# A Hymba-style decoder step on one core: loads and splits moved one stage ahead, tile order and norms rewritten at three stage borders

## The chip, the cores and the metric

The kernel runs on 1 core of one Trainium2 chip. The metric is the device time of one execution in microseconds (us); three executions give a median. One further execution was taken by the hardware profiler, and all rows below come from that one.

## What is computed

One layer over 512 prompt tokens and 8 x 4 sample tokens, 544 rows of width 1024 in float32:

```python
h  = x @ w_in                                  # queries, keys, values, delta-net inputs, gates
A  = sliding-window attention of h ; B = gated DeltaNet of h  (4 heads, state 128 x 128 for each of 8 samples)
x1 = LN(alpha*x  + concat(A, B) @ w_o)
x2 = LN(alpha*x1 + CrossAttn(x1, memory K/V))  # 4 heads over 256 memory tokens, then @ w_co
q  = x2 @ w_pq[h]            for 8 heads h      # PEER: scores = q . keys1, q . keys2, top 16 of each
hid = gelu(x2 . expert_u[e]) ; ffn = sum(gate * hid * expert_v[e])   over the experts picked
x3 = LN(alpha*x2 + ffn)
```

The delta-net states, the window's keys and values and the memory keys and values are outputs too.

## The kernel before

The kernel is written by hand as a sequence of stages: project, window, delta, cross, scores, hidden, combine. Each stage is a block with one instruction list per engine (PE the matrix engine, DVE the vector engine, ACT the scalar engine, POOL, and SP, which issues the DMAs), and semaphores order the lists against each other. At the end of a stage all engines meet in a barrier, so nothing of the next stage starts, its first DMA included, before the last instruction of the last engine and whatever SP waits for.

Tokens come in five tiles: 0 to 3 with 128 prompt tokens each, and tile 4 with the 32 sample tokens. Every float32 product is done in three passes (`passes3`, lines 196 to 198): each operand is split into a high part, which ACT makes by a rounding copy, and a low part, which DVE makes by a subtraction, and PE adds high by high, low by high and high by low. So before PE can use a loaded weight, three steps stand: the DMA, the ACT copy, the DVE subtraction.

*delta* ends with a scan over four chunks; each updates one head's state of all 8 samples (`s_s`, line 1383). SP stores the prompt state and, as one DMA after the fourth head, all sample states, and waits for both (`stored`, lines 1041 to 1045).

*cross* begins with loads of `w_o` in four parts of 1 MB, while PE transposes the mixed rows in nine half-tile groups (`MIX_TURNS`, line 1642), ACT and DVE keep the high and low parts of each (lines 1832 and 1958), then ACT and DVE split the four parts of `w_o`, and PE multiplies, first tiles 0 and 1, part by part. At its end `project2(n)` multiplies a tile by `w_co` in 48 matmuls, `residual2` and `ln2.finish` on DVE (lines 2064 and 1455 to 1460) norm it, `turn_x2` transposes it (line 207) and ACT copies it to `xt`. `LayerNorm.finish` makes three passes over a 1024-wide row after the reciprocal of the deviation.

*scores* loads `w_pq` head by head and the two key tables, transposes the keys (line 2122), splits `xt` into high and low (lines 2160 and 2190), splits each head's weights (lines 2168 and 2194), and runs 96 matmuls of 272 columns per head.

*hidden* goes over the 128 blocks of 128 experts, two to one DMA of `peer_u` (line 2351): `turn` transposes block n+1 (line 2410), ACT and DVE split it (lines 2485 and 2549), and `hidden` multiplies block n (lines 2419 to 2424). In the same time DVE does the top-16 search, and later the gate one-hots and the dot products of gathered expert rows.

## Time and profile before

| what | value |
|---|---|
| three runs | 2246.72 us median (2246.63 to 2255.86) |
| profiled execution, its own time | 2246.95 us |
| its span in the profile | 2245.0 us |
| granted PE clock, mean of the span | 0.968 of full |
| PE busy | 2101.1 us, 94% of the span |
| DVE busy | 1646.7 us, 73% |
| ACT busy | 773.6 us, 34% |
| delta ends, cross begins | 483.2 us, 491.7 us |
| cross ends, scores begins | 797.6 us, 798.9 us |
| scores ends, hidden begins | 927.5 us, 928.3 us |

Times in rows are microseconds from the start of the span. An engine that is 94% busy has 144 us in which it does nothing, and those are what the rows are read for: a number in brackets at a row's end is how long the engine stood idle before it and which instruction released it.

### The profile page before, as it was taken

The numbers are of one execution on the slowest core, as the hardware profiler recorded it, in microseconds if no ns is written. First come the engines' busy times: TensorE is split into PE (matmuls) and PEld (weight loads), VectorE is DVE, ScalarE is ACT, GpSimd is POOL, SyncE is SP. The second block draws the span as 40 slices with busy tenths as digits, with TensorE's granted clock in tenths as the row PEclk, the third lists the DMA queues.
The fourth block names the chain that finished last, engine by engine and source line by source line (L and its number), as shares of the span: only waits on it lengthen the run. The fifth ranks groups of instructions, "written<-read, shape, count | busy, mean of one in ns | idle before, by whom it ended". The sixth has DMA issues, their size and how long they took to land. (4 is left out here: it accounts for less than half of the span.)

```text
span 2245.0 us, 33848 instructions
## 1 busy us (share of the span) xinstructions
PE 2101.1 (94%) x12934; PEld 1901.1 (85%) x12934; DVE 1646.7 (73%) x3051; ACT 773.6 (34%) x1237; POOL 557.0 (25%) x354
## 2 busy tenths in 40 slices
PE   8997878969999969899999999999989999999998
PEld 8997877857965669899999999999987778787776
DVE  6634756656244342489999979999988889898898
ACT  4334332231232032123224444444443333333332
POOL 0000023000000000012211205555536556565530
PEclk9998888989999979999999999999999999999999
DMA  4223210033244040258766748898899999999993
GB/s 161 95 76 118 64 52 1 1 129 120 78 166 150 1 134 20 87 197 285 244 232 220 269 146 307 338 336 336 335 340 380 388 386 388 388 381 387 385 371 129
DMA packets 223167, 483.74 MB, mean 215 GB/s; under 512 B 11967, under 2 KB 137151, under 8 KB 221398
## 3 DMA queue, kind: packets, MB, share of 16 engines
q1 hardware_dynamic: 176982, 314.56, 39.6%
q0 software_dynamic: 46080, 167.79, 20.5%
q8 instruction: 65, 1.06, 0.2%
q14 instruction: 40, 0.33, 0.0%
HBM read 423.29 MB, written 58.36 MB: 215 GB/s over the span
## 5 line engine op out<-in xcount | busy, mean ns | idle before, releaser
L2815 PE MATMUL ps<-v_high_low,gated_high_low 128*128 128x512 f32 x2304 | 532.3, 391 | 24.6 <-ACT gated_high_low L2883 21.0
L2815 PEld LDWEIGHTS ps<-v_high_low,gated_high_low 128*128 128x128 f32 x2304 | 431.5, 188 | 125.1 <-ACT v_high_low L2881 24.0
L2419 PE MATMUL ps<-x_high_low,u_high_low 128*128 128x384 f32 x1024 | 356.0, 348 | 0.0
L2420 PE MATMUL ps<-x_high_low,u_high_low 128*128 128x384 f32 x1024 | 345.3, 337 | 0.0
L2536 POOL DMA_INDIRECT scores<-peer_u,kept x64 | 94.0, 1468 | 810.5 <-DVE kept L2656 633.5
L2907 POOL DMA_INDIRECT outputs<-peer_v,kept x138 | 247.2, 1791 | 180.1 <-DVE kept L2924 147.4
L2424 PE MATMUL ps<-x_high_low,u_high_low 128*128 128x384 f32 x1024 | 204.7, 341 | 0.0
L2494 ACT ACTIVATE kept<-ps 128x384 f32<-128x384 f32 x128 | 62.9, 491 | 405.6 <-PE ps L2424 402.4
L2420 PEld LDWEIGHTS ps<-x_high_low,u_high_low 128*128 128x128 f32 x1024 | 193.1, 189 | 0.0
L2419 PEld LDWEIGHTS ps<-x_high_low,u_high_low 128*128 128x128 f32 x1024 | 192.9, 188 | 0.0
L2987 DVE TENSOR_TENSOR v_high_low<-raw_v,v_high_low 128x1024 fp32r<-128x1024 f32 x120 | 146.2, 1218 | 51.9 <-ACT v_high_low L2881 51.9
L2549 DVE TENSOR_TENSOR u_high_low<-ps,u_high_low 128x1024 fp32r<-128x1024 f32 x128 | 156.1, 1219 | 35.3 <-ACT u_high_low L2485 34.6
L2424 PEld LDWEIGHTS ps<-x_high_low,u_high_low 128*128 128x128 f32 x1024 | 178.4, 188 | 0.0
L2924 DVE SCALAR_TENSOR_TENSOR kept<-outputs,kept 128x1024 f32<-128x1024 f32 x136 | 174.0, 1279 | 5.1 <-DMA outputs<-peer_v,kept 1.2
L2881 ACT CAST v_high_low<-raw_v 128x1024 fp32r<-128x1024 f32 x120 | 125.8, 1048 | 102.7 <-DMA raw_v<-peer_v 102.2
L2485 ACT CAST u_high_low<-ps 128x1024 fp32r<-128x1024 f32 x128 | 134.0, 1047 | 44.7 <-PE ps L2410 41.4
L2883 ACT CAST gated_high_low<-outputs 128x384 fp32r<-128x384 f32 x128 | 65.7, 513 | 240.7 <-DVE outputs L2981 237.4
L2410 PE MATMUL ps<-kept,experts 128*128 128x128 f32 x1024 | 134.3, 275 | 8.9 <-DMA experts<-peer_u 8.9
L2536 POOL DMA_INDIRECT experts<-peer_u,kept x64 | 93.1, 1455 | 151.0 <-DVE experts L2557 143.9
L2410 PEld LDWEIGHTS ps<-kept,experts 128*128 128x128 f32 x1024 | 119.6, 142 | 12.1 <-DMA experts<-peer_u 9.0
L2505 ACT COPY scores<-ps 128x512 f32<-128x512 f32 x96 | 97.9, 1135 | 0.0
L1397 POOL TENSOR_TENSOR layer<-layer 128x512 f32<-128x512 f32 (+1 forms) x10 | 11.1, 1124 | 310.5 <-PE ps L1071 310.5
(441 smaller groups left out, 4272.2 us busy)
## 6 DMA issues: line engine op xcount, KB each, us to landing
experts<-peer_u SPq DMA_DIRECT2D x64, 1024.0 KB
raw_v<-peer_v SPq DMA_DIRECT2D x60, 1024.0 KB
hidden<-kept SPq DMA_DIRECT2D x64, 384.0 KB, 3.4
gates<-scores SPq DMA_DIRECT2D x12, 2048.0 KB
first_hidden<-hidden SPq DMA_DIRECT2D x16, 768.0 KB
outputs<-gates SPq DMA_DIRECT2D x16, 768.0 KB
outputs<-hidden SPq DMA_DIRECT2D x16, 768.0 KB
first_gates<-gates SPq DMA_DIRECT2D x15, 768.0 KB
```

Source lines behind the costliest of these rows:

```text
L2410: ins = pe.transpose(bank(c, 4 * b, D)[:, P * k:P * k + P], u[:, slot, b, P * k:P * k + P], ident)
L2419: pe.matmul(o, utr[:, b, HI, k], xr[:, HI, k, 0:DN], start=(k == 0), stop=False)
L2420: pe.matmul(o, utr[:, b, HI, k], xr[:, LO, k, 0:DN], start=False, stop=False)
L2424: ins = pe.matmul(o, utr[:, b, LO, k], xr[:, HI, k, 0:DN], start=False, stop=(k == KD - 1))
L2485: act.copy(utr[:, b, HI], bank(c, 4 * b, D).rearrange("p (k a) -> p k a", k=KD)).then_inc(ut_kept, 1)
L2536: pool.indirect_dma_start(out=ring[i], out_offset=None, in_=d.peer_u[0], in_offset=bass.IndirectOffsetOnAxis(ap=ids[:, no:no + 1], axis=0) ...
L2549: v.tensor_tensor(utr[:, n % 2, LO], bank(c, 4 * (n % 2), D).rearrange("p (k a) -> p k a", k=KD), plain(utr[:, n % 2, HI]), ALU.subtract). ...
L2815: ins = pe.matmul(bank(c, 2 * t + h), gr[:, slot, x, DN * b + P * t:DN * b + P * t + P], vr[:, slot, y, D * b + 512 * h:D * b + 512 * h + ...
L2881: act.copy(vr[:, slot, HI, D * b:D * b + D], raw).then_inc(v_hi, 1)
L2907: pool.indirect_dma_start(out=ring[i], out_offset=None, in_=d.peer_v[0], in_offset=bass.IndirectOffsetOnAxis(ap=ids[:, no:no + 1], axis=0) ...
L2924: ins = v.scalar_tensor_tensor(into, row, g, into, ALU.mult, ALU.add)
L2987: v.tensor_tensor(vr[:, slot, LO, D * b:D * b + D], raw, plain(vr[:, slot, HI, D * b:D * b + D]), ALU.subtract).then_inc(v_lo, 1)
```

## The change

At the border from delta to cross: SP stores each head's sample state as soon as it is updated, and does not wait at the end of the stage; the wait moves to the head of cross, on SP and DVE. The first part of `w_o` is loaded in delta, after its uw products, and ACT rounds it in the scan's second chunk. DVE makes its low part after the fourth half-tile group; PE starts the product when five low parts stand, after the ninth group, which now shares bank 4. `mem_v` is loaded later, and some buffers move.

At the border from cross to scores: the tiles are taken in the order 0, 1, 2, 4, 3; the transposed x2 is kept as high and low parts (new function `low_x2`); the first head's `w_pq` and the keys are loaded when the sample values are used, and split between tiles. In scores the first head reads these directly, and the other heads read copies in `xr`. `LayerNorm.finish` takes two passes, the first without the deviation.

At the border from scores to hidden: the first two expert blocks are loaded in scores (`first_u`); hidden begins with the load of the next two, and the copies of the sample rows wait for two blocks to be transposed.

The order of the instructions on SP at the border from delta to cross, before (names are the tensors written and read, with their shapes):

```order
L1041 DMA dn_state_prompt<-layer 128x4x128
L1043 DMA dn_state_sample<-layer 128x32x128
L1035 UNCONDITIONAL_BRANCH
L1582 UNCONDITIONAL_BRANCH
L1585 DMA layer<-w_o 128x2x1024 x4
L1586 DMA layer<-mem_k_prompt 128x2x1024
```

and of the change:

```order
L1042 DMA layer<-w_o 128x2x1024
L1046 DMA dn_state_sample<-layer 128x8x128 x3
L1051 DMA dn_state_prompt<-layer 128x4x128
L1046 DMA dn_state_sample<-layer 128x8x128
L1036 UNCONDITIONAL_BRANCH
L1603 UNCONDITIONAL_BRANCH
L1607 DMA layer<-w_o 128x2x1024 x3
L1608 DMA layer<-mem_k_prompt 128x2x1024
```

The two branches are the stage's end and the next stage's start. One load of `w_o` and three quarters of the sample states have moved ahead.

DVE at the start of cross, before (`x_low` is the low part of a half tile, `w_o_low` that of a part of `w_o`):

```order
L1949 UNCONDITIONAL_BRANCH
L1962 TENSOR_TENSOR x_low<-layer,x_high 128x4x32
L1958 TENSOR_TENSOR x_low<-ps,x_high 128x4x128 x8
L1958 TENSOR_TENSOR x_low<-ps,x_high 128x4x32
L1967 TENSOR_TENSOR w_o_low_4829<-layer,w_o_high_4825 128x2048
```

and of the change:

```order
L1980 UNCONDITIONAL_BRANCH
L1994 TENSOR_TENSOR x_low<-layer,x_high 128x4x32
L1989 TENSOR_TENSOR x_low<-ps,x_high 128x4x128 x4
L1999 TENSOR_TENSOR w_o_low_4837<-layer,w_o_high_3294 128x2048
L1989 TENSOR_TENSOR x_low<-ps,x_high 128x4x128 x4
L1989 TENSOR_TENSOR x_low<-ps,x_high 128x4x32
L2002 TENSOR_TENSOR w_o_low_4838<-layer,w_o_high_4841 128x2048
```

The first low part of `w_o` moved from behind nine half tiles to behind four.

DVE at the end of cross, before, from the sample tile's residual on (`kept` holds the rows):

```order
L2064 SCALAR_TENSOR_TENSOR kept<-kept,ps 32x512 x2
L1440 BN_STATS layer<-kept 32x6 x2
L1442 BN_AGGR layer<-layer 32x2
L1443 TENSOR_SCALAR layer<-layer 32x1
L1455 RECIPROCAL layer<-layer 128x1
L1456 TENSOR_SCALAR kept<-kept,layer 128x1024
L1459 TENSOR_TENSOR kept<-kept,layer 128x1024
L1460 TENSOR_TENSOR kept<-kept,layer 128x1024
L1455 RECIPROCAL layer<-layer 32x1
L1456 TENSOR_SCALAR kept<-kept,layer 32x1024
L1459 TENSOR_TENSOR kept<-kept,layer 32x1024
L1460 TENSOR_TENSOR kept<-kept,layer 32x1024
```

and of the change, from the last residual on, which is now that of tile 3:

```order
L2099 SCALAR_TENSOR_TENSOR kept<-kept,ps 128x512 x2
L1452 BN_STATS layer<-kept 128x6 x2
L1454 BN_AGGR layer<-layer 128x2
L1455 TENSOR_SCALAR layer<-layer 128x1
L1468 SCALAR_TENSOR_TENSOR kept<-kept,layer 128x1024
L1470 RECIPROCAL layer<-layer 128x1
L1471 SCALAR_TENSOR_TENSOR kept<-kept,layer 128x1024
L2115 TENSOR_TENSOR x_low_turned<-ps,x_high_turned 128x4x128 x2
L2115 TENSOR_TENSOR x_low_turned<-ps,x_high_turned 128x4x32 x2
L2115 TENSOR_TENSOR x_low_turned<-ps,x_high_turned 128x4x128 x2
```

One norm of two passes stands behind the last residual where two norms of three passes stood, and behind it come the low parts of three tiles.

The diff, cut to its core:

```diff
@@ -1037,11 +1038,18 @@
         def _(sp):
             sp.dma_start(ng, d.dn_norm_g[0].partition_broadcast(P)).then_inc(gain_in, 16)
             sp.dma_start(s_s[:].rearrange("p b h v -> p (b h) v"), d.state_dn[0].rearrange("b h k v -> k (b h) v")).then_inc(states_in, 16)
+            sp.wait_ge(uw, NT)
+            sp.dma_start(w_o0, d.w_o[0].rearrange("(k p) c -> p k c", p=P)[:, 0:2]).then_inc(c.wo_in0, 16)
+
+            def store_states(h):
+                sp.wait_ge(s_new_s, h + 1)
+                sp.dma_start(d.dn_state_sample[0, :, h].rearrange("b k v -> k b v"), s_s[:, :, h]).then_inc(c.states_stored, 16)
+
+            for h in range(3):
+                store_states(h)
             sp.wait_ge(s_new, 4)
-            sp.dma_start(d.dn_state_prompt[0, 0].rearrange("h k v -> k h v"), s_p).then_inc(stored, 16)
-            sp.wait_ge(s_new_s, 4)
-            sp.dma_start(d.dn_state_sample[0].rearrange("b h k v -> k (b h) v"), s_s[:].rearrange("p b h v -> p (b h) v")).then_inc(stored, 16)
-            sp.wait_ge(stored, 32)
+            sp.dma_start(d.dn_state_prompt[0, 0].rearrange("h k v -> k h v"), s_p).then_inc(c.states_stored, 16)
+            store_states(3)
 
         @block.tensor
...
                 o = mix[0:SAMP, 4, 512 + P * n:640 + P * n]
                 act.copy(o, bank(c, 1, 512, SAMP)[:, P * n:P * n + P]).then_inc(o_out_s, 1)
+                if n == 1:
+                    act.wait_ge(c.wo_in0, 16)
+                    act.copy(c.w_oh0, w_o0).then_inc(c.wo_hi0, 1)
                 act.wait_ge(o_out_s, n + 1)
                 c.act_step.on(act)(act.activation(sq_s, o, ACT.Square, accum_out=ms[0:SAMP, 4, n:n + 1]))
...
         x, mv = self.xa[0:r, n], self.mean_var[0:r, n]
-        v.wait_ge(self.std_set, n + 1)
+        if self.place[n] == 0:
+            v.wait_ge(self.gb_in, 32)
+        step(v.scalar_tensor_tensor(x, x, mv[:, 0:1], self.gb[0:r, 0:D], ALU.subtract, ALU.mult))
+        v.wait_ge(self.std_set, self.place[n] + 1)
         step(v.reciprocal(mv[:, 1:2], mv[:, 1:2]))
-        step(v.tensor_scalar(x, x, mv[:, 0:1], mv[:, 1:2], ALU.subtract, ALU.mult))
-        if n == 0:
-            v.wait_ge(self.gb_in, 32)
-        step(v.tensor_tensor(x, x, self.gb[0:r, 0:D], ALU.mult))
-        v.tensor_tensor(x, x, self.gb[0:r, D:2 * D], ALU.add).then_inc(self.normed, 1)
...
+        v.scalar_tensor_tensor(x, x, mv[:, 1:2], self.gb[0:r, D:2 * D], ALU.mult, ALU.add).then_inc(self.normed, 1)
 
...
+TILE_ORDER = [0, 1, 2, 4, 3]
...
+    place = {n: i for i, n in enumerate(TILE_ORDER)}
...
+    def turn_bank(j):
+
+        return j if j < 8 else 4
...
-            for i in range(4):
+            sp.wait_ge(c.states_stored, 80)
+            for i in range(1, 4):
                 sp.dma_start(w_o[i], d.w_o[0].rearrange(rows, p=P)[:, 2 * i:2 * i + 2]).then_inc(wo_in[i], 16)
             sp.dma_start(mk, d.mem_k_prompt[0, 0].rearrange("(m p) h c -> p m (h c)", p=P)).then_inc(mk_in, 16)
...
                 load_values(b)
+            sp.wait_ge(v_used, NB)
+            sp.dma_start(wp_raw, d.w_pq[0, :, 0].rearrange("(k p) c -> p k c", p=P)).then_inc(wp_in, 16)
+            sp.dma_start(c.keys[:, 0], d.peer_keys1[0]).then_inc(c.keys_in, 16)
+            sp.dma_start(c.keys[:, 1], d.peer_keys2[0]).then_inc(c.keys_in, 16)
...
                 if j == 8:
-                    pe.wait_ge(x_lo, 2)
+                    pe.wait_ge(x_lo, 6)
                 for i in range(4):
                     k = 4 * h + i
-                    ins = pe.transpose(bank(c, j % 8)[:, r * i:r * i + r], mix[0:r, n, P * k:P * k + P], ident[0:r, 0:r])
+                    ins = pe.transpose(bank(c, turn_bank(j))[:, r * i:r * i + r], mix[0:r, n, P * k:P * k + P], ident[0:r, 0:r])
                 ins.then_inc(mix_turned, 1)
...
 
-            pe.wait_ge(x_lo, NM + 1)
+            pe.wait_ge(x_lo, 5)
             for p in range(4):
...
-                if n >= 2:
-                    pe.wait_ge(resid2, 2 * (n - 1))
+                if place[n] >= 2:
+                    pe.wait_ge(resid2, 2 * (place[n] - 1))
                 for h in range(2):
                     passes3(pe, bank(c, out2_bank(n, h), 512, ROWS[n]),
...
             pe.wait_ge(o_lo, KD + 1)
             turn_x2(0)
+            project2(4)
+            turn_x2(1)
             project2(3)
-            turn_x2(1)
-            project2(4)
-            for n in range(2, NT):
+            for n in (2, 4, 3):
                 turn_x2(n)
 
...
             ln2.root(act, 1)
+            act.wait_ge(wp_in, 16)
+            act.copy(wp_high, wp_raw).then_inc(wp_hi, 1)
             ln2.root(act, 2)
             keep_x2(0)
+            ln2.root(act, 4)
+            for n in (1, 2, 4):
+                keep_x2(n)
             ln2.root(act, 3)
-            keep_x2(1)
-            ln2.root(act, 4)
-            for n in range(2, NT):
-                keep_x2(n)
+            keep_x2(3)
 
...
 
+            v.wait_ge(c.states_stored, 80)
             v.wait_ge(x_hi, 1)
             v.tensor_tensor(xl[:, 0:4, SEQ:TOK], sample_mix, plain(xh[:, 0:4, SEQ:TOK]), ALU.subtract).then_inc(x_lo, 1)
             for j, (n, h) in enumerate(MIX_TURNS):
-                low_turned(j + 1, h, n, j % 8)
-            for p in range(4):
-                v.wait_ge(wo_hi, p + 1)
+                low_turned(j + 1, h, n, turn_bank(j))
+                if j == 3:
+                    v.wait_ge(c.wo_hi0, 1)
+                    v.tensor_tensor(w_ol[0], w_o[0], plain(w_oh[0]), ALU.subtract).then_inc(wo_lo, 1)
+            for p in range(1, 4):
+                v.wait_ge(wo_hi, p)
                 v.tensor_tensor(w_ol[p], w_o[p], plain(w_oh[p]), ALU.subtract).then_inc(wo_lo, 1)
 
...
-            for n in range(2, NT):
-                residual2(n)
-                if n > 2:
-                    ln2.finish(v, step, n - 1)
-            ln2.finish(v, step, NT - 1)
+
+            def low_x2(n):
+                r, cols = ROWS[n], tile_cols(n)
+                for h in range(2):
+                    v.wait_ge(x2_out, 2 * place[n] + h + 1)
+                    v.tensor_tensor(x2l[:, 4 * h:4 * h + 4, cols], bank(c, x2_bank(n, h), 4 * r).rearrange("p (k t) -> p k t", k=4),
+                                    plain(x2h[:, 4 * h:4 * h + 4, cols]), ALU.subtract).then_inc(x2_lo, 1)
+
+            residual2(2)
+            ln2.finish(v, step, 2)
+            low_x2(0)
+            v.wait_ge(wp_hi, 1)
+            v.tensor_tensor(wp_low, wp_raw, plain(wp_high), ALU.subtract).then_inc(c.wp_lo, 1)
+            residual2(4)
+            ln2.finish(v, step, 4)
+            low_x2(1)
+            residual2(3)
+            ln2.finish(v, step, 3)
+            for n in (2, 4, 3):
+                low_x2(n)
 
...
         def _(sp):
-            for h in range(PH):
-                if h >= 4:
-                    sp.wait_ge(w_lo, h - 3)
+            for h in range(1, PH):
+                if h >= 5:
+                    sp.wait_ge(w_lo, h - 4)
                 sp.dma_start(w[:, h % 4], d.w_pq[0, :, h].rearrange("(k p) c -> p k c", p=P)).then_inc(w_in[h % 4], 16)
-                if h == 0:
-                    sp.dma_start(key[:, 0], d.peer_keys1[0]).then_inc(key_in, 16)
-                    sp.dma_start(key[:, 1], d.peer_keys2[0]).then_inc(key_in, 16)
+            sp.dma_start(c.first_u, d.peer_u[0].rearrange("(b a) d -> a b d", a=P)[:, 0:2]).then_inc(c.first_u_in, 16)
 
...
             def queries(h):
-                pe.wait_ge(w_lo, h + 1)
+                if h:
+                    pe.wait_ge(w_lo, h)
+                    pe.wait_ge(x_hi, KD)
+                    pe.wait_ge(x_lo, KD)
+                else:
+                    pe.wait_ge(c.wp_lo, 1)
+                ws = [wr[:, h % 2, x] for x in (HI, LO)] if h else c.wp0
+                xs = [xr[:, x] for x in (HI, LO)] if h else c.x2
                 for i in range(4):
                     g = 4 * h + i
                     ch, half = i // 2, i % 2
                     if g >= 4:
                         pe.wait_ge(q_out, g - 3)
                     cols = slice(HALF * half, HALF * half + HALF)
-                    ins = passes3(pe, bank(c, i, HALF), [[wr[:, h % 2, x, k, NK * ch:NK * ch + NK] for x in (HI, LO)] for k in range(KD)],
-                                  [[xr[:, x, k, cols] for x in (HI, LO)] for k in range(KD)])
+                    ins = passes3(pe, bank(c, i, HALF), [[x[:, k, NK * ch:NK * ch + NK] for x in ws] for k in range(KD)],
+                                  [[x[:, k, cols] for x in xs] for k in range(KD)])
                     ins.then_inc(q_done, 1)
 
...
         def _(act):
-            for k in range(KD):
-                act.copy(xr[:, HI, k], xt[:, k]).then_inc(x_hi, 1)
             act.wait_ge(keys_turned, 1)
             act.copy(keyt[:], bank(c, 7, 2 * NK).rearrange("p (i k) -> p i k", i=2)).then_inc(keys_out, 1)
 
             def split(h):
-                act.wait_ge(w_in[h % 4], 16 * (h // 4 + 1))
+                act.wait_ge(w_in[h % 4], 16 * (h // 4 + (h % 4 > 0)))
                 if h >= 2:
                     act.wait_ge(q_done, 4 * h - 4)
                 act.copy(wr[:, h % 2, HI], w[:, h % 4]).then_inc(w_hi, 1)
 
-            split(0)
+            for k in range(KD):
+                act.copy(xr[:, HI, k], x2h[:, k]).then_inc(x_hi, 1)
             for h in range(PH):
                 if h + 1 < PH:
...
             for k in range(KD):
-                v.wait_ge(x_hi, k + 1)
-                v.tensor_tensor(xr[:, LO, k], xt[:, k], plain(xr[:, HI, k]), ALU.subtract).then_inc(x_lo, 1)
+                v.tensor_copy(xr[:, LO, k], x2l[:, k]).then_inc(x_lo, 1)
 
             def split(h):
-                v.wait_ge(w_hi, h + 1)
+                v.wait_ge(w_hi, h)
                 v.tensor_tensor(wr[:, h % 2, LO], w[:, h % 4], plain(wr[:, h % 2, HI]), ALU.subtract).then_inc(w_lo, 1)
 
-            split(0)
             split(1)
+            v.wait_ge(x_lo, KD)
             for h in range(PH):
...
             def load(q, slot):
+                if isinstance(q, int) and q == 0:
+                    return
                 after(sp, turned, q * UG - UG)
                 sp.dma_start(u[:, slot], u_rows[:, bass.ds(q * UG, UG)]).then_inc(u_in[slot], 16)
...
-                    if not isinstance(q, int) or q + 1 < NQ:
+                    if not isinstance(q, int) or 0 < q and q + 1 < NQ:
                         load(q + 1, 1 - slot)
...
-            load(0, 0)
+            load(1, 1)
+            sp.wait_ge(turned, UG)
             for i in range(QUADS):
...
-                    ins = pe.transpose(bank(c, 4 * b, D)[:, P * k:P * k + P], u[:, slot, b, P * k:P * k + P], ident)
+                    block_u = c.first_u[:, b] if isinstance(n, int) and n < UG else u[:, slot, b]
+                    ins = pe.transpose(bank(c, 4 * b, D)[:, P * k:P * k + P], block_u[:, P * k:P * k + P], ident)
                 ins.then_inc(turned, 1)
...
                 elif not isinstance(q, int) or q + 1 < NQ:
-                    pe.wait_ge(u_in[1 - slot], loads(q + 1, 1 - slot))
+                    pe.wait_ge(u_in[1 - slot], loads(q + 1, 1 - slot) - 16 * slot)
                     turn(n + 1, 1 - slot, 0)
...
```

## Rows read from the trace of the kernel before

**Rows 1.** The page, busy time of an engine and its instructions.

```profile
PE 2101.1 (94%) x12934; PEld 1901.1 (85%) x12934; DVE 1646.7 (73%) x3051; ACT 773.6 (34%) x1237; POOL 557.0 (25%) x354
```

**Rows 2.** Waits of PE over the whole span: us in total, times, longest.

```profile
PE ps L2815 <- ACT gated_high_low L2883: 21.0, 11, 8.0
```

**Rows 3.** Timeline at the end of delta: start, duration, engine, line, operation.

```profile
480.98 0.37 SPq L1043 DMA_DIRECT2D dn_state_sample<-layer  x1
...
482.90 0.28 DVE L1356 TENSOR_TENSOR layer<-layer 32x128 f32<-32x128 f32 x1
```

**Rows 4.** DMA issues: KB of one, median us from issue to landing.

```profile
dn_state_sample<-layer SPq DMA_DIRECT2D x1, 2048.0 KB, 8.6
```

**Rows 5.** Timeline at the start of cross.

```profile
491.72 6.44 PE L1642 MATMUL ps<-kept,layer 128*128 128x128 f32 x36 [12.16 <-PEq L3033]
...
493.46 0.69 DVE L1958 TENSOR_TENSOR x_low<-ps,x_high 128x512 fp32r<-128x512 f32 x1 [1.15 <-ACT x_high L1832]
...
496.87 2.78 DVE L1958 TENSOR_TENSOR x_low<-ps,x_high 128x512 fp32r<-128x512 f32 x5 [0.16 <-ACT x_high L1832]
...
500.51 8.90 DVE L1967 TENSOR_TENSOR w_o_low<-layer,w_o_high 128x2048 fp32r<-128x2048 f32 x4 [0.86 <-ACT w_o_high L1839]
...
502.95 0.76 PE L196 MATMUL ps<-w_o_high,x_high 128*128 128x512 f32 x1 [4.80 <-DVE w_o_low L1967]
...
504.30 1.90 ACT L1839 CAST w_o_high<-layer 128x2048 fp32r<-128x2048 f32 x1 [0.23 <-DMA layer<-w_o]
```

**Rows 6.** Timeline at the end of cross.

```profile
786.70 1.03 PE L207 MATMUL ps<-kept 128*128 128x128 f32 x8
...
787.61 1.27 DVE L1440 BATCH_NORM_STATS2 layer<-kept 32x6 f32<-32x512 f32 x2
...
792.78 1.97 PE L207 MATMUL ps<-kept 128*128 128x128 f32 x8 [5.05 <-DVE kept L1460]
...
796.91 0.64 ACT L1465 COPY kept<-ps 128x128 f32<-128x128 f32 x2 [1.53 <-PE ps L207]
```

**Rows 7.** Timeline at the start of scores.

```profile
798.87 4.47 ACT L2160 CAST x_high_low<-kept 128x544 fp32r<-128x544 f32 x8 [1.33 <-PEq L3033]
...
806.21 3.88 ACT L2168 CAST w_pq_high_low<-queries 128x2048 fp32r<-128x2048 f32 x2
...
805.22 0.69 PE L2122 MATMUL ps<-kept,queries 128*128 128x128 f32 x2 [7.98 <-DMA queries<-peer_keys]
810.58 0.56 PE L196 MATMUL ps<-x_high_low,w_pq_high_low 128*128 128x272 f32 x1 [4.68 <-DVE w_pq_high_low L2194]
```

**Rows 8.** Timeline at the end of scores and the start of hidden.

```profile
928.28 0.37 SPq L2351 DMA_DIRECT2D experts<-peer_u  x1
...
928.33 2.80 DVE L2580 MAX8 experts<-scores 128x8 f32<-128x128 f32 x14 [0.88 <-PEq L3033]
...
935.69 3.68 PE L2410 MATMUL ps<-kept,experts 128*128 128x128 f32 x16 [8.86 <-DMA experts<-peer_u]
...
943.91 1.03 PE L2410 MATMUL ps<-kept,experts 128*128 128x128 f32 x8
```

**Rows 9.** Windows: length, busy (x) of PE, PEld, DVE, ACT, POOL, PE clock, DMA.

```profile
498.20:502.90 4.70, 0.00 (x0) 0.00 (x0) 3.84 (x6) 4.70 (x5) 0.00 (x0) 0.70 1.03 417
...
623.00:624.90 1.90, 0.00 (x0) 0.00 (x0) 1.87 (x2) 1.85 (x8) 0.00 (x0) 1.00 0.37 65
...
926.90:935.60 8.70, 0.00 (x0) 0.00 (x0) 3.35 (x16) 0.00 (x0) 0.00 (x0) 0.69 0.71 199
```

**Rows 10.** Windows of the hidden stage: its search part and its gate part.

```profile
945.00:1331.00 386.00, 385.70 (x2433) 382.78 (x2432) 355.24 (x1236) 134.04 (x171) 60.38 (x64) 1.00 0.66 229
1331.00:1663.00 332.00, 332.00 (x2316) 331.65 (x2315) 331.04 (x383) 158.55 (x193) 171.08 (x94) 1.00 0.87 322
```

**Rows 11.** DVE groups of the page, and of 738 to 798 us.

```profile
L2924 DVE SCALAR_TENSOR_TENSOR kept<-outputs,kept 128x1024 f32<-128x1024 f32 x136 | 174.0, 1279 | 5.1 <-DMA outputs<-peer_v,kept 1.2
...
L2064 DVE SCALAR_TENSOR_TENSOR kept<-kept,ps 128x512 f32<-128x512 f32 (+1 forms) x8 | 5.5, 683 | 23.7 <-PE ps L198 23.6
```

81 lines of the change are left out of this document (47 added, 34 removed).

## The prediction

> **What bounds the kernel now.** I read the page first. PE is busy 2101.1 us of 2245.0 [rows 1], so an edit can pay only where PE stands idle, 144 us in all, or by giving PE less to do; this change gives it the same products. So I went to the waits of PE. The largest group is 21.0 us in the combine stage [rows 2], which the diff doesn't touch. Next come five single stops at the three stage borders that it does touch, and the timeline shows each with its releaser: 12.16 us before the first transposes of cross and 4.80 us before its first product [rows 5], 5.05 us before a transpose at the end of cross [rows 6], 7.98 and 4.68 us at the start of scores [rows 7], 8.86 us at the start of hidden [rows 8]. Together they are 43.5 us, 1.9% of the time. The question is how much of each the change can close before the next thing is late.
>
> The sum is made against the profiled execution's own 2246.95 us, which lies 0.2 us above the median of the three runs.
>
> **Border 1, the barrier.** DVE's last work of delta ends at 482.90 + 0.28 = 483.2, but SP issued the 2048 KB store of the sample states at 480.98 [rows 3] and waits for it: 8.6 us [rows 4], to 489.6. Cross begins at 491.72 [rows 5], 2.1 us later. The change takes SP's wait out, so the barrier follows DVE. Its price I read at the other borders: ACT's last copy of cross ends at 796.91 + 0.64 = 797.55 [rows 6] and ACT starts scores at 798.87, 1.3 us later [rows 7]. Cross then begins at 483.2 + 1.3 = 484.5, a gain of 7.2; with 2.1 for the barrier it is 6.4. The wait moves to DVE and SP at the head of cross. Behind it stand all of DVE's low parts, for which PE waits, and three loads of w_o. Only the last head's quarter is still under way: 8.6 / 4 = 2.2 us, landed at 483.2 by size, at 489.6 if its time doesn't shrink with size. DVE's first low part of a transposed tile starts 1.7 us after the stage's start [rows 5], here 486.2, so the bounds are a loss of 0 and of 3.4. I take 0, since the time of a 2 MB store is mostly bytes. The four extra issues on SP take 0.37 us each [rows 3] and stand between waits.
>
> **Border 1, the first product.** Before, it starts at 502.95, 11.2 us into the stage, behind nine low parts and the first low part of w_o. Low parts start 3.41 / 4 = 0.85 us apart (493.46 to 496.87, four steps) and one of w_o takes 8.90 / 4 = 2.2 us [rows 5]. In the new order four low parts end at 1.7 + 3 x 0.85 + 0.7 = 5.0 us, w_o's at 7.2, the fifth at 7.9; PE then makes the ninth group, four of the 36 transposes, some 0.5 us, and starts at 8.4. Gain 2.8. The ACT copy for this part, 1.9 us, moves into delta, where ACT has the time (34% busy over the span) [rows 1]; if it were exposed it would cost those 1.9. The later parts are not late: four loads landed by 504.30, 12.6 us after the stage's start, so three need 9.5, and ACT wants the third only after nine copies and two casts, past 12. One part is 24 of PE's matmuls, over 5 us, against 2.2 for DVE's next low part.
>
> **Border 2, the end of cross.** The last product ends at 786.70 in both orders (the same work, another tile order). From there, with today's durations: DVE's statistics begin 0.9 later and take 1.3 [rows 6], plus 0.4 for the two small steps; then two passes at 1.28 [rows 11] with the reciprocal between, 2.7. The last norm stands at 5.3 us. Then PE's wait for tile 2's first low half, 0.7; tile 3's two half transposes at the low clock, 1.97 / 2 = 1.0 each [rows 6], a copy of 0.6 and a low part of 0.7: 9.3 us, to 796.0, and 1.3 for the barrier gives 797.3. Before it is 798.9. Gain 1.6. The new work before the last product (low parts of tiles 0 and 1, four at 0.7, and w_pq's at 2.2) lies in the 23.6 us for which DVE waits on PE there [rows 11]; without that cover it would cost 5.0.
>
> **Border 2, the start of scores.** PE's first product comes 810.58 - 798.87 = 11.7 us into the stage, held first by the keys' DMA and then by ACT's x copies, its w_pq cast and DVE's low part [rows 7]. All four stand ready in the new order, and only the key transposes, 0.7 us, are left. Gain 11.0. The same splitting work still has to be done, but for head 1: ACT's 4.5 us of copies and 3.88 / 2 = 1.9 for a cast, DVE's 2.2, ends at some 9.5 us, or at 11.5 if w_pq's load needs as long as the 7.4 us from issue to PE's start seen for a 1 MB load in hidden [rows 8]. Eight heads take PE from 810.58 to hidden's start at 928.28 [rows 7, 8], 14.7 us each, scores included. Head 1's products follow directly on head 0's 96, before head 0's scores, so I put head 0 alone at 12 us, an estimate, and head 1 is wanted at 0.7 + 12 = 12.7. That covers it by 1 to 3 us, and I cost it at nothing; each us that it is later than that costs 1 us.
>
> **Border 3.** Hidden begins at 928.28 and PE waits until 935.69 for the first two blocks [rows 8]. They are loaded in scores after the last weights, on a queue with nothing else to do. Gain 7.4 in the start. PE's next need is block 2, at 943.91, 8.2 us after its start. The clock matters here: in the 8.70 us gap it averages 0.69, so it fell to the lower level inside it, as in the 4.7 us gap in cross, but in a gap of 1.9 us it stayed at 1.00 [rows 9]. The new gap is that of the barrier, about 1.4 us, so I take the upper level, which saves about 1.9 us: sixteen transposes in 2.1 instead of 3.68, and the first few products. But block 2 is now loaded only at 928.3 and lands 5 to 7.4 us later, PE wants it after 6.3, and part of the 1.9 is lost. I take 8.8 for this border, between 7.4 and 9.3.
>
> The Trainium skill, "TensorE: Matmul & The Clock Gate", section "Part 1: The HAM clock gate", has the lower clock as the state into which an engine falls back once it has idled, not at once. By that rule a short border keeps the upper level and the gain here is 8.8; a clock that fell at every border would leave 7.4. The two gaps that fell and the one that didn't [rows 9] agree with it.
>
> **Can hidden use it?** In its search part DVE is busy 355 of 386 us, so it has 31 us to give, and its first wait ends with PE's start, since its first 14 searches take 2.8 us [rows 8, 10]. In the gate part DVE is busy 331.04 of 332 and PE 332.00 [rows 10]: they run in step, with PE the one that never waits. Both shift together. The later stages start at barriers and shift whole.
>
> **Sum.** 7.2 + 2.8 + 1.6 + 11.0 + 8.8 = 31.4 us. 2246.95 - 31.4 = 2215.5 us, 1.4% faster. The norms' shorter passes in the first norm fall into DVE's slack and count for nothing.
>
> **The rivals.**
>
> *All borders close* (chance 0.77): 2215.5; its own range, from the bounds above (0.8 and 3.4 at border 1, 1.4 and 0.5 at border 3, and 1 or 2 us for the clock at the first product), is 2210 to 2222.
>
> *Hidden gives its part back* (0.10): DVE, 95 to 100% busy, is the bound where PE comes earlier, or block 2 comes late. For it: 331.04 of 332. Against it: the 31 us of slack ahead. Time 2215.5 + 8.8 = 2224.
>
> *Scores' start is only half closed* (0.06): head 1's high and low parts or its load are late by 5 us or so. Then 2220 to 2226. For it: copies for all of x now stand in front of head 1's cast.
>
> *No change* (0.04): the waits come back one by one downstream, over 20 us of them.
>
> *Slower* (0.03): in the gate part, 48 blocks in 332 us, DVE waits for gathered rows, whose DMAs now meet other traffic. Two dot products stand in each block of 6.9 us, and DVE has 0.02 us to spare in it. A wait of 31.4 / 48 = 0.65 us in every block takes the whole gain; 0.9 us gives 2258. The trace has nearly no such wait now.
>
> **How the numbers follow.** The range has to leave out 2 in 10: 2209 to 2225 takes in the first three cases and leaves out the last two and the tails. A difference of 0.5%, 11 us, is about what a measurement of this kernel tells from none (the three runs spread over 9). Faster than 2235.5: 0.93; same 0.04; slower 0.03.
>
> **What would show it.** In the changed profile: cross starts near 484.5, its first product 8.4 us later; scores starts 10.6 us after cross's last product (12.2 before), and its first product 0.7 after that; hidden's first transposes start with the stage at clock 1.0, and PE waits little for block 2. The gate part still takes 332 us. The prediction is wrong if DVE's or SP's wait for the stored states lasts past 1.7 us into cross, if PE waits for head 1 in scores, or if the time from hidden's barrier to its end shrinks by less than 7 us.

## The result and the profile after

| what | before | change |
|---|---|---|
| executions, median | 2247.03 us (2246.63 to 2255.86, 4) | 2228.3 us (2226.44 to 2229.36, 4) |
| ratio to before | | 0.9906, interval 0.9881 to 0.9932 |
| profiled execution, its own time | 2246.95 us | 2228.68 us |
| its span | 2245.0 us | 2226.6 us |

The change is 0.94% faster. It was forecast at 2215.5 us with a range of 2209 to 2225, so the sign is right and the size is not: 18.7 us in place of 31.4, and outside the range by 3 us. The page of the change begins:

```profile
span 2226.6 us, 33908 instructions
PE 2109.9 (95%) x12934; PEld 1910.4 (86%) x12934; DVE 1641.7 (74%) x3051; ACT 773.2 (35%) x1237; POOL 569.1 (26%) x354
```

PE does the same 12934 matmuls, but is busy 8.8 us longer than in [rows 1]. Matmuls that take longer are the first hint: waits at a border can't do that, the clock can.

**Where the time went.** PE makes the same number of matmuls in both kernels, so the n-th of one trace can be set against the n-th of the other wherever the order is the same. How far the change is ahead (+) or behind (-), in us:

| at this place | before | change | ahead |
|---|---|---|---|
| project, 101st matmul | 26.16 | 27.83 | -1.68 |
| window, products of the 7th unit of attention | 264.15 | 266.64 | -2.49 |
| window, 19th dense product after the 8th | 275.10 | 284.92 | -9.82 |
| delta, near its end | 476.32 | 485.70 | -9.38 |
| cross, 3501st matmul (w_o's products) | 544.38 | 544.27 | +0.12 |
| cross, w_co's products | 742.38 | 742.43 | -0.05 |
| scores, near its end | 917.31 | 905.55 | +11.76 |
| hidden, transposes of block 2 | 944.02 | 924.49 | +19.53 |
| hidden, near its end | 1669.66 | 1650.10 | +19.56 |
| combine, near its end | 2219.68 | 2200.98 | +18.70 |

The three borders give 9.5, 11.8 and 7.8 us, 29.1 of the forecast 31.4, and hidden passes its part on whole. But the change arrives at the first border 9.4 us late, out of stages whose work it doesn't touch, and combine loses 0.9. That is 29.1 - 9.4 - 0.9 - 0.1 = 18.7.

The start of cross in the timeline of the change (start, duration, engine, line, operation; in brackets the idle time before and its releaser), which answers to [rows 3, 5]:

```profile
490.36 0.37 SPq L1046 DMA_DIRECT2D dn_state_sample<-layer  x1
492.28 0.28 DVE L1367 TENSOR_TENSOR layer<-layer 32x128 f32<-32x128 f32 x1
...
494.90 5.83 PE L1669 MATMUL ps<-kept,layer 128*128 128x128 f32 x32 [5.96 <-PEq L3091]
...
499.81 2.28 DVE L1999 TENSOR_TENSOR w_o_low<-layer,w_o_high 128x2048 fp32r<-128x2048 f32 x1
502.01 2.68 DVE L1989 TENSOR_TENSOR x_low<-ps,x_high 128x512 fp32r<-128x512 f32 x5
...
502.75 0.63 PE L1669 MATMUL ps<-kept,layer 32*128 32x32 f32 x4 [2.01 <-DVE x_low L1989]
503.31 0.80 PE L196 MATMUL ps<-w_o_high,x_high 128*128 128x512 f32 x1
```

PE starts 2.35 us after DVE's last work of delta, where before it was 8.54 [rows 3, 5]. No engine waits for the stored states: in the view of the state stores each of the four quarters lands 3.2 us after its issue, the last so at 493.6, before cross has begun. The first product comes 8.4 us after PE's first transposes, as forecast.

The end of cross and the start of scores, answering to [rows 6, 7]:

```profile
786.78 1.64 PE L207 MATMUL ps<-kept 128*128 128x128 f32 x16
...
789.33 1.28 DVE L1468 SCALAR_TENSOR_TENSOR kept<-kept,layer 128x1024 f32<-128x1024 f32 x1
...
790.84 1.28 DVE L1471 SCALAR_TENSOR_TENSOR kept<-kept,layer 128x1024 f32<-128x1024 f32 x1
...
792.88 1.94 PE L207 MATMUL ps<-kept 128*128 128x128 f32 x8 [4.46 <-DVE x_low_turned L2115]
...
794.67 1.49 DVE L2115 TENSOR_TENSOR x_low_turned<-ps,x_high_turned 128x512 fp32r<-128x512 f32 x2 [0.95 <-ACT x_high_turned L1967]
...
797.88 0.66 PE L2172 MATMUL ps<-kept,peer_keys 128*128 128x128 f32 x2 [3.06 <-PEq L3091]
798.20 0.58 PE L196 MATMUL ps<-x_high_turned,w_pq_high 128*128 128x272 f32 x1
...
805.18 2.29 DVE L2248 TENSOR_TENSOR w_pq_high_low<-queries,w_pq_high_low 128x2048 fp32r<-128x2048 f32 x1 [4.39 <-ACT w_pq_high_low L2222]
```

DVE's last low part ends at 796.16 (forecast 796.0) and the first product follows 0.3 us after PE's start of the stage. Head 1's low part is ready at 807.5, 9.6 us into the stage (forecast 9.5), and PE never waits in scores. The start of hidden, answering to [rows 8]:

```profile
916.65 0.37 SPq L2407 DMA_DIRECT2D experts<-peer_u  x1
916.70 2.80 DVE L2638 MAX8 experts<-scores 128x8 f32<-128x128 f32 x14 [1.01 <-PEq L3091]
916.70 1.94 PE L2468 MATMUL ps<-kept,first_u 128*128 128x128 f32 x16 [1.62 <-PEq L3091]
...
924.33 1.09 PE L2468 MATMUL ps<-kept,experts 128*128 128x128 f32 x8 [0.98 <-DMA experts<-peer_u]
```

PE stands 1.62 us in place of 8.86, makes its sixteen transposes in 1.94 us in place of 3.68, at the upper level, and then waits 0.98 us for block 2, which the forecast had named.

**What is late before the first border.** Between the seventh unit of attention and the 19th of the dense products behind the eighth, 7.3 of the 9.4 us arise. The windows view shows busy time, count and granted clock (PEclk, the third number from the right) from 264 to 284 us; before:

```profile
264.00:284.00 20.00, 18.07 (x154) 17.55 (x154) 11.59 (x27) 8.20 (x14) 0.00 (x0) 1.00 0.19 61
```

and the change:

```profile
264.00:284.00 20.00, 17.67 (x92) 16.85 (x91) 9.01 (x24) 5.35 (x12) 0.00 (x0) 0.58 0.21 66
```

PE is as busy in both, but gets 92 matmuls done in place of 154: the granted clock is 1.00 in the one and 0.58 in the other, that is, 2.4 GHz throughout against 1.2 GHz for most of it. In the timeline the same sixteen products take 2.00 us before and 3.68 in the change:

```profile
267.13 2.00 PE L674 MATMUL ps<-layer 128*128 128x64 f32 x16 [1.16 <-ACT layer L780]
```

```profile
270.67 3.68 PE L674 MATMUL ps<-layer 128*128 128x64 f32 x16 [1.16 <-ACT layer L780]
```

Neither the work nor the waits differ. Stretches at 1.2 GHz are nothing rare in this stage: in earlier units the one trace has the level from 250.9 to 257.7 us and the other from 253.6 to 260.4 (granted clock 0.50 in both). But the one that follows, from 267.2 to 284.3 us, only the change has. So the question for the chip was whether the change brings this low stretch, or whether it comes and goes.

### The profile page after: what moved, and what is told of

Its sections match the earlier page's. It is cut to its first block and busy times, and to the rows that moved or that the text cites. A ratio compares the mean times of both kernels' runs of the same rounds, so it can differ in the third digit from the quotient of the medians.

```text
span 2226.6 us, 33908 instructions
## 1 busy us (share of the span) xinstructions
PE 2109.9 (95%) x12934; PEld 1910.4 (86%) x12934; DVE 1641.7 (74%) x3051; ACT 773.2 (35%) x1237; POOL 569.1 (26%) x354
## 5 line engine op out<-in xcount | busy, mean ns | idle before, releaser
L2965 POOL DMA_INDIRECT outputs<-peer_v,kept x138 | 256.7, 1860 | 170.4 <-DVE kept L2982 137.6
## 6 DMA issues: line engine op xcount, KB each, us to landing
first_hidden<-hidden SPq DMA_DIRECT2D x16, 768.0 KB, 18.7
```

The lines of the kernel that those rows point to most:

```text
L2965: pool.indirect_dma_start(out=ring[i], out_offset=None, in_=d.peer_v[0], in_offset=bass.IndirectOffsetOnAxis(ap=ids[:, no:no + 1], axis=0) ...
```

## The experiments

A landmark table serves all of them (us, from the timelines; "barrier 1" is from DVE's last end in delta to PE's first transposes of cross, "first w_o" from there to PE's first product, "border 2" from the end of the last w_co product to the first w_pq product, "border 3" from the end of scores to PE's start in hidden):

| trace | barrier 1 | first w_o | border 2 | border 3 |
|---|---|---|---|---|
| before | 8.54 | 11.24 | 23.72 | 8.86 |
| e1_before_again | 8.55 | 11.28 | 23.41 | 9.22 |
| change | 2.35 | 8.41 | 11.26 | 1.62 |
| e2_after_again | 2.35 | 8.41 | 11.07 | 1.62 |
| e3_mem5_earlier | 2.35 | 8.41 | 11.08 | 1.62 |
| e4_no_first_u | 2.35 | 8.21 | 11.25 | 9.00 |
| e5_one_store | 8.78 | 8.21 | 11.25 | 1.62 |
| e6_norm3 | 2.34 | 8.41 | 12.35 | 1.62 |
| e7_late_wpq | 2.35 | 8.41 | 21.79 | 1.64 |
| e8_spread | 2.35 | 8.38 | 10.99 | 1.62 |
| e9_before_spread | 8.55 | 11.24 | 23.34 | 8.20 |
| e10_spread_again | 2.34 | 8.21 | 11.26 | 1.62 |
| e11_w_low_last | 2.35 | 10.19 | 11.26 | 1.62 |
| e12_w_low_first | 2.35 | 6.28 | 11.10 | 1.62 |

### Both kernels again

No edit. 

> The kernel before, unchanged, once more with a profile. In the first pair of traces the change is 9.38 us late at the end of delta, in stages whose work did not change, and 7.3 us of that arise between 265 and 285 us, where PE's granted clock is 0.5 in the trace of the change and 1.0 in that of before. Theory 'chance': that stretch at the low level comes and goes from execution to execution whatever the kernel. Then some executions of before have it too and lie near 2255 (one of four already does, 2255.86), others near 2247, and the mean granted clock of the slow ones is lower by about 17.1/2/2250 = 0.004. Theory 'the change brings it': before never has it, and all executions lie within 2 us of 2247.

The 12 executions lie in two groups, 2246.3 to 2249.7 (five) and 2254.6 to 2256.3 (seven), median 2254.6; ratio to before 0.9996 (0.998 to 1.0012), as it must be. The profiled one is of the upper group, and it has the low stretch:

```profile
264.00:284.00 20.00, 18.84 (x102) 18.25 (x101) 9.02 (x24) 3.19 (x9) 0.00 (x0) 0.57 0.15 49
```

Matched matmul by matmul it is level with the first trace of before until the seventh unit (0.05 us behind), 7.4 us behind after the eighth, and 7.6 behind at the end. The mean granted clock is 0.965 to 0.967 in the lower group and 0.962 to 0.964 in the upper.

> The change, unchanged, once more with a profile. Theory 'chance': some executions lack the low stretch of the window stage at 267 to 284 us and come out near 2228 - 7.3 = 2221, others near 2228. Theory 'the change brings it': all lie at 2226 to 2230, and the profile has PE at the low level from about 267 to 284 us again.

Four executions: 2230.71, 2220.82, 2221.74 and 2219.49 us. The profiled one, 2230.71, has granted clock 0.57 from 264 to 284 us and 97 matmuls there. The mean clock of the whole is 0.969 in it and 0.973 to 0.974 in the other three. So the low stretch comes and goes in both kernels. Over the whole record the code of before ran 58 times: 29 above 2253 us, 29 below 2252, with both kinds on each of the three chips that were used for e1 to e12. The change ran 8 times: 5 at 2226.4 to 2230.7, 3 at 2219.5 to 2221.8. The theory "the change brings it" falls; whether it makes the stretch a little more or less frequent, 8 executions can't say.

What this does to a comparison of few executions is plain here. The same two kernels gave 0.9906 (0.9881 to 0.9932) first and now 0.9852 (0.9828 to 0.9877), that is, 18.7 us and then 33 us (medians 2254.23 and 2221.28). The two intervals don't overlap: they speak of the executions that were drawn and not of the groups behind them.

### One border at a time

e4 undoes the third border:

```diff
-            sp.dma_start(c.first_u, d.peer_u[0].rearrange("(b a) d -> a b d", a=P)[:, 0:2]).then_inc(c.first_u_in, 16)
...
-            load(1, 1)
-            sp.wait_ge(turned, UG)
+            load(0, 0)
...
-                    block_u = c.first_u[:, b] if isinstance(n, int) and n < UG else u[:, slot, b]
```

> The change without its third border: the first two expert blocks are loaded when hidden begins, as before. From the comparison of the first two traces border 3 gave 7.8 us (the first transposes 7.2 us earlier and at the full clock, less 1.0 us of waiting for block 2). Theory 'borders add up': hidden's product loop is 7.8 us later against the end of scores and the whole is 7 to 8.5 us slower than the change, 2236. Rival 'hidden gives it back': DVE is the bound in hidden, and the whole is slower by under 4 us.

Executions 2229.39, 2237.48, 2233.42, 2239.3. The profiled one is 2229.39 and has no low stretch; against the change's lower group (2219.5 to 2221.8) that is 7.7 to 9.9 us more. Hidden starts as before:

```profile
908.02 0.37 SPq L2404 DMA_DIRECT2D experts<-peer_u  x1
...
915.46 3.27 PEld L2463 LDWEIGHTS ps<-kept,experts 128*128 128x128 f32 x16 [9.19 <-DMA experts<-peer_u]
```

Against the trace of before it is 20.38 us ahead at the end of scores and 19.80 at block 2's transposes: the border gives nothing, where in the change it gave 7.8. And the 19.80 stay to the end of hidden: nothing is given back there.

e5 undoes the store:

```diff
-            for h in range(3):
-                store_states(h)
...
-            store_states(3)
+            sp.wait_ge(s_new_s, 4)
+            sp.dma_start(d.dn_state_sample[0].rearrange("b h k v -> k (b h) v"), ...).then_inc(c.states_stored, 16)
+            sp.wait_ge(c.states_stored, 32)
```

> The change with the stored states as before: one 2 MB store after the fourth head, and SP waits for it at the end of delta. The early first part of w_o stays. Theory 'the store sets the barrier': cross starts 8.5 us after DVE's last instruction of delta and not 2.3 (as in the first two traces), and everything after it is 6.2 us later. Forecast term: 7.2. Rival 'the store is hidden anyway': the barrier falls where DVE ends and the shift is under 1 us. The whole time is 6 us more than that of the change in the same clock pattern of the window stage (2227 where that has no low stretch at 265 us, 2235 where it has).

```profile
483.02 0.38 SPq L1051 DMA_DIRECT2D dn_state_sample<-layer  x1
...
484.95 0.28 DVE L1367 TENSOR_TENSOR layer<-layer 32x128 f32<-32x128 f32 x1
...
494.00 6.10 PE L1669 MATMUL ps<-kept,layer 128*128 128x128 f32 x32 [12.40 <-PEq L3091]
```

8.78 us from DVE's end to PE's start, as before (8.54), against 2.35: the store, and SP's wait for it at the stage's end, are worth 6.4 us. The times alone would not show that so closely: four executions lie at 2229.1 to 2239.22 us, median 2235.21, and the profiled one, 2229.1, which has no low stretch, is 7.3 to 9.6 above the change's lower group.

e6 gives the norm its three passes back:

```diff
-        step(v.scalar_tensor_tensor(x, x, mv[:, 0:1], self.gb[0:r, 0:D], ALU.subtract, ALU.mult))
...
+        step(v.tensor_scalar(x, x, mv[:, 0:1], mv[:, 1:2], ALU.subtract, ALU.mult))
+        step(v.tensor_tensor(x, x, self.gb[0:r, 0:D], ALU.mult))
+        v.tensor_tensor(x, x, self.gb[0:r, D:2 * D], ALU.add).then_inc(self.normed, 1)
```

> The change with LayerNorm.finish in three passes again, tile order and halves kept. Theory 'only the last tile's norm is on the path': one pass of 1.28 us more between cross's last product and the start of scores, 12.4 us in place of 11.1; less than 0.5 us anywhere else. Rival 'DVE is full at the end of cross': three or four norms of the last tiles queue, and scores starts 2.6 to 4 us later.

```profile
788.98 0.81 DVE L1468 TENSOR_SCALAR kept<-kept,layer 128x1024 f32<-128x1024 f32 x1
789.83 1.23 DVE L1471 TENSOR_TENSOR kept<-kept,layer 128x1024 f32<-128x1024 f32 x1
791.09 1.23 DVE L1472 TENSOR_TENSOR kept<-kept,layer 128x1024 f32<-128x1024 f32 x1
```

Border 2 takes 12.35 in place of 11.1 to 11.3. The passes are 3.27 us against 2.56, 0.7 more, and the first of them must now wait for ACT's root, which the change's first pass covers. Only the last norm is on the path. The four executions, 2228.75 to 2229.65, and the trace (granted clock at the lower level from 266.5 to 283.6 us) belong to the upper group, in which the change lies at 2226.4 to 2230.7; a part of 1 us can't be read from times of that spread.

e7 loads the first head's weights and the keys when scores begins (the three DMAs, ACT's cast and DVE's low part move from cross into scores):

```diff
         def _(sp):
+            sp.dma_start(wp_raw, d.w_pq[0, :, 0].rearrange("(k p) c -> p k c", p=P)).then_inc(wp_in, 16)
+            sp.dma_start(c.keys[:, 0], d.peer_keys1[0]).then_inc(c.keys_in, 16)
+            sp.dma_start(c.keys[:, 1], d.peer_keys2[0]).then_inc(c.keys_in, 16)
             for h in range(1, PH):
```

> The change, but w_pq of the first head and the keys are loaded when scores begins and split there, ahead of the x copies; x2 stays in halves. Theory 'the load is the whole of the first product's wait': the load takes about 7 us, the cast 1.9, the low part 2.2, so the first product comes 11 to 11.5 us into scores in place of 0.8, and the end of scores is 10.5 us later. Rival 'part of it comes back': head 1's parts were late in the change and are ready now, so the end of scores is only 8 us later.

```profile
796.07 0.37 SPq L2156 DMA_DIRECT2D layer<-w_pq  x1
...
802.06 0.69 PE L2169 MATMUL ps<-kept,peer_keys 128*128 128x128 f32 x2 [8.83 <-DMA peer_keys<-peer_keys]
...
804.99 2.29 DVE L2243 TENSOR_TENSOR w_pq_low<-layer,w_pq_high 128x2048 fp32r<-128x2048 f32 x1 [10.40 <-ACT w_pq_high L2222]
...
807.33 0.60 PE L196 MATMUL ps<-x_high_turned,w_pq_high 128*128 128x272 f32 x1 [4.58 <-DVE w_pq_low L2243]
```

The first product is 11.3 us into the stage, the end of scores 10.5 us later than in e2's trace, which matches it until then to within 0.1 us. So the early load and split give 10.5 of border 2's 11.8 us. Executions: 2229.38 to 2238.24, median 2230.62 us.

### The low stretch of the window stage

In every trace of the old order that has it, the clock falls in the same work: units seven and eight, each eight transposes (1.03 us), 1.16 us idle, sixteen products of 64 columns (2.0 us), and then 36 narrow products of the sample scores. e3 puts a memory projection, 48 products of 256 columns, between the two units:

```diff
-MEM_AFTER = {0: 1, 1: 2, 3: 3, 5: 4}
+MEM_AFTER = {0: 1, 1: 2, 3: 3, 5: 4, 6: 5}
...
-            project_memory(5)
             project_memory(6)
...
-            keep_memory(5)
-            split(7)
             act.wait_ge(small_dve, 3)
```

> The change, and in the window stage one of the eight memory projections (48 dense products) is made after the seventh unit of attention and not after the eighth, so the sparse stretch of PE in which the clock fell (units seven and eight and the sample scores, in the trace of the change 263.4 to 281.4 us) has dense work in its middle. Theory 'sparse work lets the clock fall': the low stretch that begins at 267 us does not come there, the end of the window stage comes about 7 us earlier than in the change, and the time is near 2221. Rival 'the order costs elsewhere': the low stretch moves behind the projection, to the eighth unit and the sample scores, and the time stays at 2226 to 2230.

Median 2222.51 us (2219.64 to 2224.26, 5 executions), ratio 0.9857 (0.9836 to 0.9879).

```profile
262.00:274.50 12.50, 10.41 (x88) 10.18 (x88) 5.29 (x6) 6.11 (x7) 0.00 (x0) 1.00 0.40 127
274.50:284.80 10.30, 10.30 (x52) 10.12 (x52) 3.99 (x19) 2.21 (x8) 0.00 (x0) 0.50 0.00 0
```

Both theories have a part: the stretch doesn't come at 264, and a shorter one comes at 274.5, in the eighth unit and the sample scores. The window stage ends 5.0 us earlier than in e2's trace and 2.7 later than in e4's, which has no such stretch; but e3's trace came to the seventh unit over 1 us ahead of both. Counted from there on, e2's loses 7.5 us against before, e3's 4.0 and e4's none.

e8 also moves the projection before it:

```diff
-MEM_AFTER = {0: 1, 1: 2, 3: 3, 5: 4, 6: 5}
+MEM_AFTER = {0: 1, 1: 2, 3: 3, 4: 4, 6: 5}
```

> The variant of e3 with one more projection moved: units of attention and projections stand as u0 p1 u1 p2 u2 u3 p3 u4 p4 u5 u6 p5 u7 sample p6 p7. In e3's trace the low stretch came at 274.5 to 284.8 us, in unit eight and the sample scores, and cost about 2.7 us against an execution with none. Theory 'what counts is how long PE's sparse work lasts before a dense piece': no sparse run is longer than in e3, the low stretches stay at 6.8 to 10.2 us, times 2219 to 2224 with no second group near 2229. Rival 'it is luck': times spread as those of the change, 2219 to 2231.

2219.27, 2221.41, 2220.45, 2220.16: no second group. From 264 to 284 us the clock is 0.92:

```profile
264.00:284.00 20.00, 18.84 (x149) 18.49 (x149) 10.68 (x27) 7.01 (x13) 0.00 (x0) 0.92 0.04 14
```

It isn't high throughout: from 260.5 to 267.3 us the granted clock is 0.50, so 6.8 us at the lower level are left, and what is gone is the stretch of 17 us.

The order was then put into the kernel before (e9) and e8 was run once more (e10), on one chip against the same runs. Both traces have 0.85 from 264 to 284 us, again a short stretch in place of the long one.

> The kernel before with the two projections of the window stage moved as in e8, and nothing else. e8 was never late by the 7 us stretch, so against it this gives the change's own worth free of that stretch. Theory 'the borders are worth what the traces show': e8 gained 9.5 (border 1), 11.8 (border 2) and 7.1 (border 3) in its trace, 28.5 with rounding, less about 1 us in the combine stage, so this one lies 27.5 above e8, near 2247.5, in one group without the second one near 2255. Rival 'the forecast's sum was right and the first traces are off': 31.4 above e8, 2252.

> e8 once more, on the chip and against the same runs as e9. Theory 'shorter sparse runs': all executions at 2219 to 2222 again. Rival 'luck': a second group near 2228.

| kernel | median, range, executions | ratio to before |
|---|---|---|
| before | 2250.03 us, 2246.1 to 2260.05, 17 | |
| e9, before with the window order | 2248.99, 2247.22 to 2253.61, 12 | 0.9991 (0.9976 to 1.0005) |
| e10, change with the window order | 2221.57, 2220.54 to 2223.93, 5 | 0.9872 (0.985 to 0.9894) |

Eleven of e9's twelve lie in 3.4 us, where before spreads over 14. It is no faster than before's lower group; it lacks the upper one. The difference of e9 and e10, 27.4 us, is what the change is worth when the stretch is out of play (27.5 expected; 31.4 forecast).

### The order at the start of cross

e11 puts w_o's first low part behind all nine half tiles again, and PE's first product behind all of them; e12 puts it ahead of them. Both stand on e8.

The edit of e11 (e12 has the same two lines ahead of the loop, and leaves PE's wait as it is):

```diff
-            pe.wait_ge(x_lo, 5)
+            pe.wait_ge(x_lo, NM + 1)
...
             for j, (n, h) in enumerate(MIX_TURNS):
                 low_turned(j + 1, h, n, turn_bank(j))
-                if j == 3:
-                    v.wait_ge(c.wo_hi0, 1)
-                    v.tensor_tensor(w_ol[0], w_o[0], plain(w_oh[0]), ALU.subtract).then_inc(wo_lo, 1)
+            v.wait_ge(c.wo_hi0, 1)
+            v.tensor_tensor(w_ol[0], w_o[0], plain(w_oh[0]), ALU.subtract).then_inc(wo_lo, 1)
```

> e8 with the order at the start of cross undone: w_o's first low part stands behind all nine half tiles and PE's first product waits for all nine. The early load and cast stay. Theory 'the order is worth its low parts': nine low parts 0.85 us apart and one of 2.3 us end some 11 us into the stage, so the first product comes 2.6 us later than in e8 (forecast term 2.8) and everything behind it as well. Rival 'the product was not on the path': part 1 of w_o was late anyway and the middle of cross is under 1 us later.

```profile
491.12 2.68 DVE L1986 TENSOR_TENSOR x_low<-ps,x_high 128x512 fp32r<-128x512 f32 x5 [0.16 <-ACT x_high L1857]
...
493.72 2.28 DVE L1995 TENSOR_TENSOR w_o_low<-layer,w_o_high 128x2048 fp32r<-128x2048 f32 x1
...
496.15 0.77 PE L196 MATMUL ps<-w_o_high,x_high 128*128 128x512 f32 x1 [3.85 <-DVE w_o_low L1995]
```

The first product comes at 10.19 us in place of 8.38, 1.8 later and not 2.6: the last five low parts end after 2.7 us, for ACT had copied ahead. 2223.06 us (2220.21 to 2224.95), 1.5 above e10.

> e8 with w_o's first low part ahead of the half tiles on DVE, which stands idle there for 2.7 us at the stage's start. Theory 'DVE's order sets the first product': low parts of w_o at 0.4 to 2.7 us of the stage, the fifth low part of x at 6.4, the ninth group and the first product at 7.1 in place of 8.4 us; 1.3 us faster in all, 2219. Rival 'the next part is late': ACT's cast of part 1 stands behind the ninth group's copy, PE waits for its low part, and the gain is under 0.5 us.

```profile
488.76 2.28 DVE L1993 TENSOR_TENSOR w_o_low<-layer,w_o_high 128x2048 fp32r<-128x2048 f32 x1
...
490.96 5.06 DVE L1986 TENSOR_TENSOR x_low<-ps,x_high 128x512 fp32r<-128x512 f32 x9
...
494.45 0.50 PE L196 MATMUL ps<-w_o_high,x_high 128*128 128x512 f32 x1
```

2218.08 us (2215.68 to 2220.63, 5 executions), ratio 0.9851 (0.9828 to 0.9873): the fastest kernel here, 3.5 us below e10 by medians, 32 below the executions of before that were measured beside it. The first product is 6.3 us into the stage, not 7.1, because the nine low parts that have stood in line run 5.06 / 9 = 0.56 us apart and not 0.85. That is 1.9 to 2.1 us against e8 and e10; from PE's start in cross to its last w_co product it is 3.0 us against e10's trace and 3.4 against e8's. The rest arises where the clock differs. Against e8, 1.3 us arise in the first products, in whose time (492 to 496 us) the granted clock is 0.58 there and 0.93 in e12; against e10, 1.0 us arises between 605 and 628 us, and from 614 to 623 the granted clock is 0.62 there and 0.81 in e12. So about 2 us are the order's, and no run shows that the rest comes with the edit.

## Why the prediction was wrong, point by point

**Border 1, the barrier (7.2).** Right in kind, 6.2 in size (8.54 to 2.35 us); e5 has 6.4 (8.78 to 2.35). The barrier behind DVE's last work cost 2.3 us here where the forecast took 1.3 from the border to scores. The value of 2.1 that it named beside it would have been right. The wait for the stored states never showed, and the quarter's landing (3.2 us) lies between the bounds of 2.2 and 8.6.

**Border 1, the first product (2.8).** 11.24 to 8.41 is 2.8, and the steps came as summed: w_o's low part ended 7.2 us into the stage. By e11 the order is worth 1.8 of it. The rest would be the early load and cast, which the forecast didn't count by itself: before, DVE stood 0.86 us for ACT's cast of this part [rows 5], and in e11 its low part follows the half tiles at once. No run takes the early cast back alone. A further 0.5 us came from the clock in the first products.

**Border 2 (1.6 + 11.0 = 12.6).** 23.72 to 11.26 is 12.5. The early w_pq is 10.5 of it (e7), the norm's passes about 1.1 (e6). Of the 12.5 only 11.8 were left at the end of scores: 4.9 us of the first products now run at the lower level, until 803.1 us, where before it was 3.5, from 810.58 to 814.1. That term, 0.7 us, was missing. In the prediction's list of stops, "five single stops" are six; their sum of 43.5 is right.

**Border 3 (8.8).** 7.8. The start gave 7.2, the upper clock level 1.2 by the first product (3.33 to 2.17 us) and more in the products behind it, and block 2 took 0.98 back (1.95 in e2's trace).

**Hidden and combine.** Hidden lost nothing in the first pair, as forecast; in e2's trace it lost 1.5 us, all behind the longer wait for block 2, after which the clock was low for 3.4 us. The rival "hidden gives its part back" and the slower one fall. Against the first trace of before, combine loses 0.9 us in the change, 0.7 to 1.8 in e2 and the variants of the change up to e11, 3.1 in e12, and 0.6 and 0.2 in kernels of before (e1, e9); "The later stages start at barriers and shift whole" holds only to 1 or 2 us, and what takes them stays open.

**The step that failed** is the one that seemed to need no working: "The sum is made against the profiled execution's own 2246.95 us, which lies 0.2 us above the median of the three runs." It took all that lies ahead of the first border to last as long in the changed kernel's executions as in that one trace. It is 7 to 8 us longer in about half of the executions of before, and was in all four of the change's first ones, going by their times and mean clock (0.968 to 0.970). One of the three runs, 2255.86, had said so. The text named that spread and used it only as the error of a measurement; no term and no end of the range came from it. With 31.4 less the borders' 2.3 and combine's 0.9, the forecast would have been 2218.8 for the lower group (measured 2219.5 to 2221.8) and some 2227 for the upper one (2226.4 to 2230.7).

The Trainium skill, "TensorE: Matmul & The Clock Gate", section "Part 1: The HAM clock gate", says that the monitor runs freely and isn't reset at a kernel's start, so that one kernel's slow products vary between executions. The two groups agree with it. It doesn't by itself tell before's trace from e1's: their low stretches lie within 0.2 us of each other up to 257.8 us, and only e1 has the next one. The page's section "A second HAM failure mode: psum-queue depth-cycling" has a clock that swings where PE pauses often and briefly between groups of matmuls. The two units of the window stage, whose longest pause is 1.16 us, would fit it; no run here separates the pauses from the narrow products. The prediction used the rule on idling alone.

**What stays open:** why this execution has the stretch and that one doesn't. The traces of both kinds are the same work within 0.1 us up to the fall (before and e1). And 1.7 us of the change's lateness arise in its first 30 us, where the low stretches of the start also lie differently. They too vary by execution, in both kernels: the lateness there is 1.1 us in e2, 2.2 in e5, none in e3 and e8, and 0.1 and 1.3 in two kernels of before (e1, e9). No run was made to separate them. Four of four high in the first measurement would be 1 in 16 for an even chance; it wasn't followed further.

## What to carry to other kernels

Look at the single runs before the sum is made: three times of which one is 9 us off can be two groups and not an error, and a forecast against one profiled execution needs a chance for each. Where the same matmuls take twice as long in one trace, match them one by one and read the granted clock, before anything at the changed places is blamed. Sparse matmul work with short pauses is worth breaking up with dense work that is there anyway: in the kernel before (e9) that cost nothing and halved the spread, from 14 us to 6.4, though it didn't lower the best time.
